# A one-layer decoder on eight cores: copies of transposed tiles two tiles later, and three sets of weights loaded one stage earlier

### Which function is being tuned?

```python
h = rms_norm(x, norm_mix_g[l])
proj = h @ w_in[l]
da_q, da_k, da_v, ml_q, ml_k, ml_v, ml_if, ml_o, mg = jnp.split(proj, SPLIT_POINTS, axis=-1)
a_out = diff_attention(da_q, da_k, da_v, lam[l], lam_init, da_norm_g[l])
...
m_out = mlstm(ml_qc, ml_kc, ml_v, if_pre[..., :ML_HEADS], if_pre[..., ML_HEADS:], ml_o, ml_norm_g[l])
gate = jax.nn.sigmoid(mg + b_merge[l])
g_a, g_m = jnp.split(gate, [D_MODEL], axis=-1)
merged = g_a * (a_out @ w_branch_a[l]) + g_m * (m_out @ w_branch_m[l])
x = x + merged @ w_out[l]
hm = rms_norm(x, norm_mlp_g[l])
x = x + jnp.square(jax.nn.relu(hm @ w_ff1[l])) @ w_ff2[l]
...
return rms_norm(x, norm_final_g)
```

### What was edited?

Nothing is added to or taken from what is computed, and the instructions are the same but for the loads of w_out, which come in two halves.

- **Norm.** Four PSUM banks in place of two. The copy of tile i-2 stands behind the scale (ACT) or the multiplication (DVE) of tile i; PE's transposes of tile i wait for the copy of tile i-4 in place of i-2.
- **Out-projection.** DVE adds tile t+1 ahead of the multiplication of tile t, and copies tile t-2 (ACT too) in place of t-1. PE runs the first column half of tiles 0 and 1, then their second half, and from tile 2 on the transposes of t-2 behind the matmuls of t in place of t-1.
- **Loads.** Attention's first set of `Wd` gets a fourth tile; when the projections of head 6 are done it holds nothing live, and POOL loads the first `Wm` set there during head 7. The first half of w_out is loaded into that place in the last eighth of merge, when set 0 is no longer read. The other half follows after merge's barrier, and behind it on POOL's queue the first two `Wf` loads, into the place of `mT`, which merge was the last to read. The third `Wf` load stays behind the out-projection's barrier. `uT` moves to the place of `mgT`.

```diff
+        def copy_out(i):
+            e.wait_ge(n_tr.h, i + 1)
+            n_cpa.on(e.copy(out=hT[:, :, i * 128:(i + 1) * 128], in_=bankb(i % 4).rearrange("p (k t) -> p k t", k=8)))
...
             e.wait_ge(a_self.h, c)
             n_rs.on(e.activation(out=sc0[:, 4 * i + 2:4 * i + 3], in_=sc0[:, 4 * i + 1:4 * i + 2],
                                  func=AF.Exp, scale=-0.5))
-            if i % 2:
-                e.wait_ge(n_tr.h, i + 1)
-                n_cpa.on(e.copy(out=hT[:, :, i * 128:(i + 1) * 128],
-                                in_=bankb(i % 2).rearrange("p (k t) -> p k t", k=8)))
+            if i % 2 and i >= 3:
+                copy_out(i - 2)
+        copy_out(NT - 1)
 
     def norm_dve(e):
         e.wait_ge(cst_sp.h, 64)
...
+        def copy_out(i):
+            e.wait_ge(n_tr.h, i + 1)
+            n_cpv.on(e.tensor_copy(out=hT[:, :, i * 128:(i + 1) * 128], in_=bankb(i % 4).rearrange("p (k t) -> p k t", k=8)))
...
-            if i % 2 == 0:
-                e.wait_ge(n_tr.h, i + 1)
-                n_cpv.on(e.tensor_copy(out=hT[:, :, i * 128:(i + 1) * 128],
-                                       in_=bankb(i % 2).rearrange("p (k t) -> p k t", k=8)))
+            if i % 2 == 0 and i >= 2:
+                copy_out(i - 2)
+        copy_out(NT - 2)
...
-            if i >= 2 and i % 2 == 0:
-                e.wait_ge(n_cpv.h, i // 2)
-            if i >= 2 and i % 2 == 1:
-                e.wait_ge(n_cpa.h, i // 2)
+            if i >= 4 and i % 2 == 0:
+                e.wait_ge(n_cpv.h, i // 2 - 1)
+            if i >= 4 and i % 2 == 1:
+                e.wait_ge(n_cpa.h, i // 2 - 1)
...
-                ins = e.transpose(out=bankb(i % 2)[:, kc * 128:(kc + 1) * 128],
+                ins = e.transpose(out=bankb(i % 4)[:, kc * 128:(kc + 1) * 128],
...
+    W0 = TA.off
+    Wd0 = [TA.take([128, 8, 128], BF16) for _ in range(4)]
     Pb = [[TA.take([128, 512], BF16) for _ in range(2)] for _ in range(2)]
     maskb = TA.take([128, 8, 512], BF16)
-    Wd = [[TA.take([128, 8, 128], BF16) for _ in range(3)] for _ in range(2)]
+    Wd1 = [TA.take([128, 8, 128], BF16) for _ in range(3)]
+    Wd = [Wd0, Wd1]
+    wm_ld = [[sig('wm_ld%d%d' % (s, j)) for j in range(4)] for s in range(2)]
...
+    def load_wm(e, dc):
+        srcs = (wslice(C_MG + dc * 128, 128), wslice(C_MG + 1024 + dc * 128, 128), wsq(w_a, dc * 128, 128), wsq(w_m, dc * 128, 128))
+        for j in range(4):
+            wm_ld[dc % 2][j].on(e.dma_start(out=Wm[dc % 2][j], in_=srcs[j]), 16)
...
+        e.wait_ge(t_pj.h, 140)
+        load_wm(e, 0)
...
     TA = Arena(big, T0, TOT)
     mgT = TA.take([128, 8, S // 2], BF16)
-    Wm = [[TA.take([128, 8, 128], BF16) for _ in range(4)] for _ in range(2)]
+    TA = Arena(big, W0 + 8192, TOT)
+    Wm = [Wd0, [TA.take([128, 8, 128], BF16) for _ in range(4)]]
+    Wout = [Arena(big, W0 + 8192 * s, TOT).take([128, 8, 512], BF16) for s in range(2)]
+    wout_ld = [sig('wout_ld0'), sig('wout_ld1')]
-    wm_ld = [[sig('wm_ld%d%d' % (s, j)) for j in range(4)] for s in range(2)]
     def merge_pool(e):
-        def load_wm(dc):
-            srcs = (wslice(C_MG + dc * 128, 128), wslice(C_MG + 1024 + dc * 128, 128), wsq(w_a, dc * 128, 128), wsq(w_m, dc * 128, 128))
-            for j in range(4):
-                if dc >= 2:
-                    e.wait_ge(c_mm.h, 16 * (dc - 2) + 12 + j + 1)
-                wm_ld[dc % 2][j].on(e.dma_start(out=Wm[dc % 2][j], in_=srcs[j]), 16)
-
-        load_wm(0)
         for dc in range(8):
             if dc + 1 < 8:
-                load_wm(dc + 1)
+                if dc >= 1:
+                    e.wait_ge(c_mm.h, 16 * dc)
+                load_wm(e, dc + 1)
+            else:
+                e.wait_ge(c_mm.h, 16 * dc)
+                wout_ld[0].on(e.dma_start(out=Wout[0], in_=wsq(w_o, 0, 512)), 16)
             for m in range(4):
                 it = 4 * dc + m
                 e.wait_ge(c_t.h, 2 * it + 2)
...
-    TA = Arena(big, T0 + 32768, TOT)
-    Wout = TA.take([128, 8, 1024], BF16)
+    TA = Arena(big, W0 + 16384, TOT)
...
-    uT = Arena(big, R3, T0).take([128, 8, S // 2], BF16)
+    uT = Arena(big, T0, W0).take([128, 8, S // 2], BF16)
...
-        wout_ld.on(e.dma_start(out=Wout, in_=wsq(w_o, 0, 1024)), 16)
+        wout_ld[1].on(e.dma_start(out=Wout[1], in_=wsq(w_o, 512, 512)), 16)
+        for n in range(2):
+            load_wf(e, n)
...
                                   in_=hmb[t % 2][:, kc * 128:(kc + 1) * 128], identity=identb)
             o_tr.on(ins)
 
-        e.wait_ge(wout_ld.h, 16)
-        for t in range(NPAIR):
-            for half in range(2):
-                if t >= 2:
-                    e.wait_ge(o_x1.h, 2 * (t - 2) + half + 1)
-                for kc in range(8):
-                    ins = e.matmul(bank(2 * (t % 2) + half), lhsT=mgT[:, kc, t * 128:(t + 1) * 128],
-                                   rhs=Wout[:, kc, half * 512:(half + 1) * 512], start=(kc == 0), stop=(kc == 7))
-                o_mm.on(ins)
-            if t:
-                tr(t - 1)
+        def proj(t, half):
+            if t == 0:
+                e.wait_ge(wout_ld[half].h, 16)
+            if t >= 2:
+                e.wait_ge(o_x1.h, 2 * (t - 2) + half + 1)
+            for kc in range(8):
+                ins = e.matmul(bank(2 * (t % 2) + half), lhsT=mgT[:, kc, t * 128:(t + 1) * 128],
+                               rhs=Wout[half][:, kc, :], start=(kc == 0), stop=(kc == 7))
+            o_mm[half].on(ins)
+
+        proj(0, 0), proj(1, 0), proj(0, 1), proj(1, 1)
+        for t in range(2, NPAIR):
+            proj(t, 0), proj(t, 1)
+            tr(t - 2)
+        tr(NPAIR - 2)
         tr(NPAIR - 1)
 
     def outp_act(e):
...
-            if t:
-                cp(t - 1)
+            if t >= 2:
+                cp(t - 2)
...
                 e.wait_ge(o_tr.h, t + 1)
                 o_cpv.on(e.tensor_copy(out=hmT[:, :, t * 128:(t + 1) * 128], in_=bankb(4 + t % 2).rearrange("p (k t) -> p k t", k=8)))
 
-        for t in range(NPAIR):
+        def add(t):
+            e.wait_ge(x2_ld[t % 2].h, 16 * (t // 2 + 1))
             for half in range(2):
-                e.wait_ge(o_mm.h, 2 * t + half + 1)
-                if half == 0:
-                    e.wait_ge(x2_ld[t % 2].h, 16 * (t // 2 + 1))
+                e.wait_ge(o_mm[half].h, t + 1)
                 o_x1.on(e.tensor_tensor(out=x1[:, t, half * 512:(half + 1) * 512], in0=bank(2 * (t % 2) + half),
                                         in1=xin2[t % 2][:, half * 512:(half + 1) * 512], op=ALU.add))
+
+        add(0)
+        e.wait_ge(gA_ld.h, 48)
+        for t in range(NPAIR):
+            if t + 1 < NPAIR:
+                add(t + 1)
             e.wait_ge(o_x1.h, 2 * t + 2)
             e.wait_ge(o_rs.h, t + 1)
-            if t == 0:
-                e.wait_ge(gA_ld.h, 48)
             if t >= 2:
                 e.wait_ge(o_tr.h, t - 1)
             o_hm.on(e.scalar_tensor_tensor(out=hmb[t % 2], in0=x1[:, t, :], scalar=scw[:, 4 * t + 2:4 * t + 3], in1=gbcA,
                                            op0=ALU.mult, op1=ALU.mult))
-            if t:
-                cp(t - 1)
-        cp(NPAIR - 1)
-
-
-    TA = Arena(big, T0, TOT)
-    Wf = [TA.take([128, 8, 1024], BF16) for _ in range(3)]
+            if t >= 2:
+                cp(t - 2)
+        cp(NPAIR - 2)
+
+
+    TA = Arena(big, W0 + 16384, TOT)
+    Wf = [Arena(big, o, TOT).take([128, 8, 1024], BF16) for o in (R3, R3 + 16384, W0)]
     rl = [TA.take([128, 512], F32) for _ in range(2)]
     outt = [TA.take([128, 1024], F32) for _ in range(2)]
     junk5 = TA.take([128, 1024], BF16)
...
+    def load_wf(e, n):
...
     def mlp_pool(e):
...
-        for n in range(3):
-            load_wf(n)
+        load_wf(e, 2)
```

More of the change, by code:

```diff
@@ L1110, in mlp_sp @@
             out_st[t % 2].on(e.dma_start(out=out3[t], in_=outt[t % 2]), 16)
[L1112 to L1127 removed]
+    def load_wf(e, n):
+        g = n // 2
+        if n >= 3:
+            if n % 2 == 0:
+                e.wait_ge(f_2.h, 32 * ((n - 3) // 2) + 32)
+            else:
+                e.wait_ge(f_1.h, 32 * ((n - 3) // 2) + 32)
+        if n % 2 == 0:
+            src = w_1[:, g * 1024:(g + 1) * 1024].rearrange("(kc p) f -> p kc f", p=128)
+        else:
+            src = w_2[g * 1024:(g + 1) * 1024, :].rearrange("(fc p) d -> p fc d", p=128)
+        wf_ld[n % 3].on(e.dma_start(out=Wf[n % 3], in_=src), 16)
+    def mlp_pool(e):
+        load_wf(e, 2)
         for g in range(4):
@@ L1136, in mlp_pool @@
             if 2 * g + 3 < 8:
[L1137 removed]
+                load_wf(e, 2 * g + 3)
             if 2 * g + 4 < 8:
[L1139 removed]
+                load_wf(e, 2 * g + 4)
     def mlp_pe(e):
```

17 lines of the change are left out of this document (1 added, 16 removed).

### What does the profiler show before the change?

One profiled execution on the slowest core, in us unless ns is written; L12 is line 12 of the kernel. 1 busy time (PEld: TensorE's weight loads), 2 busy tenths in 40 slices (PEclk: granted clock), 3 DMA queues, 4 the chain that ended last, 5 costly groups with the idle time before them and its releaser, 6 DMA issues.

```text
span 3089.6 us, 49311 instructions; the slowest of 8 cores (3069.7 to 3089.6 us)
## 1 busy us (share of the span) xinstructions
PE 2295.2 (74%) x15802; PEld 1303.0 (42%) x15802; DVE 1137.4 (37%) x2868; ACT 1294.9 (42%) x3165; POOL 256.9 (8%) x267
## 2 busy tenths in 40 slices
PE   1244665656656479797979788888889966999997
PEld 1121333333335346464645555555534422444443
DVE  3346666666665423232323141414112223112115
ACT  3412444443436064746474747474721122220123
POOL 0000000000000100000000000000023201341340
PEclk9976777777769789898989898989899988999999
DMA  5321001001000310100101010000044235213102
GB/s 148 82 28 12 9 5 18 4 1 18 1 1 2 43 11 2 11 9 4 12 1 12 1 12 1 2 1 2 1 42 41 28 99 109 51 28 55 28 1 109
DMA packets 96810, 80.98 MB, mean 26 GB/s; under 512 B 69608, under 2 KB 78312, under 8 KB 96424
## 3 DMA queue, kind: packets, MB, share of 16 engines
q0 software_dynamic: 86288, 41.31, 10.9%
q1 hardware_dynamic: 10272, 36.51, 3.9%
HBM read 110.73 MB, written 8.39 MB: 39 GB/s over the span
## 4 chain that ended last, share of the span: by engine, by line
PE 55%; DVE 21%; issue 10%; ACT 9%; DMA 3%; DVEq 1%; ACTq 0%; POOL 0%; SPq 0%; POOLq 0%
PE psum L774 10%; PE psum L759 9%; PE psum L1151 7%; PE psum L968 7%; PE psum L1162 7%; DVE big L597 4%; PE psum L824 4%; PE psum L762 4%; PE psum L809 2%; DVE big L568 1%; DVE big L906 1%; DVE big L908 1%; DVE big L233 1%; ACT big L487 1%; ACT big L489 1%
## 5 line engine op out<-in xcount | busy, mean ns | idle before, releaser
L852 ACT ACTIVATE big<-psum 128x512 bf16<-128x512 f32 (+3 forms) x1280 | 603.0, 534 | 417.2 <-PE psum L762 356.5
L774 PE MATMUL psum<-big 128*128 128x129 bf16 x4352 | 416.6, 231 | 164.7 <-ACT big L852 162.3
L774 PEld LDWEIGHTS psum<-big 128*128 128x128 bf16 x4352 | 324.2, 103 | 370.5 <-issue 243.5
L759 PE MATMUL psum<-big 128*128 128x512 bf16 x1280 | 443.2, 400 | 0.0
L380 PE MATMUL psum<-big 128*128 128x512 bf16 x512 | 212.1, 589 | 152.1 <-DVE big L568 152.1
L901 DVE RECIPROCAL big<-psum 128x1 f32<-128x1 f32 x128 | 20.5, 160 | 634.6 <-PE psum L774 634.6
L1151 PE MATMUL psum<-big 128*128 128x512 bf16 x1024 | 223.5, 381 | 19.3 <-DMA big<-w 19.3
L1162 PE MATMUL psum<-big 128*128 128x512 bf16 x1024 | 223.4, 379 | 17.4 <-DVE big L1191 8.8
L968 PE MATMUL psum<-big 128*128 128x512 bf16 x1024 | 222.9, 381 | 6.3 <-DMA big<-w_in 6.3
L1173 ACT ACTIVATE big<-psum 128x512 f32<-128x512 f32 x128 | 76.5, 598 | 338.0 <-PE psum L1151 334.0
L1191 DVE TENSOR_TENSOR big<-psum,big 128x512 f32<-128x512 f32 x128 | 87.0, 690 | 354.4 <-PE psum L1162 354.4
(11 more groups left out here) (163 smaller groups left out, 2690.8 us busy)
## 6 DMA issues: line engine op xcount, KB each, us to landing
big<-xl SPq DMA_DIRECT2D x8, 2048.0 KB, 10.1
big<-w POOLq DMA_DIRECT2D x8, 2048.0 KB, 13.9
big<-w_in POOLq DMA_DIRECT2D x48, 256.0 KB, 5.3
big<-xl SPq DMA_DIRECT2D x16, 512.0 KB, 3.6
out<-big SPq DMA_DIRECT2D x16, 512.0 KB, 2.6
big<-w_in POOLq DMA_DIRECT2D x8, 512.0 KB, 11.7
big<-vb SPq DMA_DIRECT2D x5, 512.0 KB, 5.7
big<-w_a POOLq DMA_DIRECT2D x8, 256.0 KB, 5.9
```

What stands on the lines that cost most here:

```text
L759: ins = e.matmul(bank(bk), lhsT=KTx[:, i * 128:(i + 1) * 128], rhs=QTx[:, m * 512:(m + 1) * 512], start=True, stop=(not general))
L774: ins = e.matmul(oreg(a, u), lhsT=Pb[a][i % 2][:, u * 128:(u + 1) * 128], rhs=Vg[:, i, 0:129], start=(i == 0 and (u == 0 or (u == 3 and a ...
L852: t_e.on(e.activation(out=Pb[a][i % 2][:, c0:512], in_=bank(2 * (i % 2) + a)[:, c0:512], func=AF.Exp, scale=0.125))
```

### What were the times without the change?

| | |
|---|---|
| median of three runs (lowest, highest) | 3094.42 us (3092.41, 3096.39) |
| the profiled execution | 3090.62 us |
| its span on the slowest core (core 5) | 3089.6 us |
| spans of the eight cores | 3069.7 to 3089.6 us |
| busy on that core: PE, PEld, DVE, ACT, POOL | 2295.2, 1303.0, 1137.4, 1294.9, 256.9 us |
| norm; mLSTM and attention; merge; out-projection; MLP | 158, 2099, 230, 109, 493 us |

### What did the forecast say?

It saw no engine bounding the norm but a ring of waits, a second ring in the out-projection, and PE waiting for weights at stage starts; 61 + 5 + 24 + 17 = 107 us saved, forecast 2987 us, range 2974 to 3010.

### Faster or slower?

Run time went down by 3.4%.

The changed kernel takes **2989.22 us** (median; the profiled execution 2988.59, span 2987.5 on core 4) against 3095.39 before on the same chip: 0.9663 of the time before, interval 0.9646 to 0.9679. The forecast was 2987, 0.965 of the 3094.42 it set out from. Disturbed executions, which came up with every kernel, are left out of all ratios.

What follows compares the result with a forecast made beforehand.

Steps and rivals of the forecast that it cites:

- the loads decide: Norm: a buffer of x comes round every 19.35 us against 17.0 for two groups on ACT; 61 us saved.
- square sums wait for x: Norm, a sign to look for: ACT's square sums wait for x at every group from the second on.
- x slows down: Norm, rival: loads of x running nearly without pause take 16.4 us; the norm saves 43, total 3005 us; chance 0.14.
- ACT is the bound: Norm, rival: loads of x take 7.75 us or less, so ACT's 8.5 decides; 69 saved, total 2979 us; chance 0.08.
- Merge and MLP: Starts of both stages: weights loaded early, so PE starts at the barrier; 5 us saved in merge, 17 in the MLP.
- I take 14, so 2502.1: Out-projection's start: w_out's half 1 lands 14 us after issue, at 2502.1 (ends 10.3 and 20.5); 9.7 us saved.
- It just fits: Out-projection: an `xin2` load beside the MLP weights lands after 5.7 us, within the 6.6 us available.
- xin2 comes late: Out-projection, rival: late `xin2` or other waits; at 12.3 a load 18 less, 6 saved; total 2999 to 3005; chance 0.10.
- if `xin2` holds up DVE: Out-projection: one of the signs that would show the forecast to be wrong.
- half 1 at 10.3: Out-projection: the upper end of that stage's term, 29 us saved if w_out's second half lands after 10.3 us.
- the stage saves 24: Out-projection: DMA engines take turns between queues, so SP's loads do not stand behind POOL's; PE bounds at 3.95 us per tile.
- The rival that would have made it slower: MLP: PE runs at its lower clock, 0.20 us more per matmul, up to 3397 us in all; chance 0.03.

Runs made afterwards that it cites:

- e4: The changed kernel with three buffers for x in the norm in place of two: 2983.53 us, 0.9637 of before.
- e9: The changed kernel with four PSUM banks kept in the norm but each copy directly behind its own tile: 3052.86 us in its profiled execution.
- e10: The changed kernel with the norm's new order of copies but only two PSUM banks: 0.9667 of before.
- e2: The changed kernel with the first two `Wf` loads moved back behind the out-projection's barrier: 2997.01 us, 0.9680 of before.
- e1: The kernel before with only the norm's change (four PSUM banks, copies two tiles later): 3024.11 us, 0.9773 of before.
- e8: The edits of e4, e5 and e6 together, plus attention's first weights issued before POOL's wait and DVE's clears before its gain-row wait: 2975.00 us, 0.9625.
- e5: The changed kernel with the out-projection's x loaded straight into `x1`, all 16 loads issued at the stage's start: 2988.89 us, 0.9686 of before.
- e6: The changed kernel with both halves of w_out loaded in merge, in the gain rows' place: 2975.76 us in its profiled execution, 0.9628 of before.

### Why was the prediction right, and where it was wrong?

**Norm: right, step by step.** 61 forecast, 61.3 measured. The step that set a group's 8.5 us on ACT against a buffer's 19.35 us and ended in "the loads decide" holds: two tiles take 4.16 on ACT (4.25 forecast), x lands after 8.6 to 10.6 us from the third load on (10.1 taken), and the stage ends at 96.95 (95.9). One sign was named too broadly: square sums wait for x at five of the seven groups after the first, not at every one. e4 shows the bound by removing it. The rivals "x slows down" and "ACT is the bound" fell, the second only as long as x has two buffers. e9 and e10 add what the trace alone did not say: PSUM banks had no part in it.

**Merge and MLP: right.** 4.2 against 5, and 16.9 against 17. (The first `Wm` set was loaded some 160 us ahead of its use, not 280; nothing hung on that.) The first two `Wf` pieces landed 33 and 51 us after their issue, in a stage of 94; e2 gives the MLP's wait back when they are not loaded early.

**Out-projection: the mechanism was right, its size was not.** 24 forecast, 13.9 measured on the slowest core (some 16 between the medians of the eight). Two steps failed, both on the DMA side. "I take 14, so 2502.1" for half 1: it took 17.9 on core 4. Equal shares with SP's transfers of the same core come near on the cores that start first (13.0 to 13.5) and on all eight without early `Wf` loads (13.0 to 14.8, e2). On the others, core 4 among them, it is 16.1 to 17.9, and the prediction has no term for what the `Wf` loads do there. And "It just fits" for `xin2`, on 5.7 us: it took 8.9 to 9.8 beside `Wf` (8.2 to 10.7 over the eight cores), in a slack of 6.6; without `Wf` it took 3.3 to 4.7 (e2). The row that I took, a single 512 KB transfer issued half a microsecond ahead of w_out, was too kind; the 12.3 that I kept as the rival's price was too harsh. The rival "xin2 comes late" came true in part, and with it a sign that the prediction had named ("if `xin2` holds up DVE"): it costs 6.35 us and not 18. One of its ends is off as well: half 1 at 10.3 would have saved 28 and not 29, by its own 24.4 and 3.7. The rest of the term stands: behind the weights a tile takes 3.90 us (3.95 forecast) with PE never waiting, and without them the stage takes 80.1 to 83.0 (e2), where I had 84.3.

On the one rule weighed there, from the Trainium skill, "DMA: Bandwidth & Descriptors", section "Queues, rings and completion order": the engines do go on serving SP's queue while POOL's 4 MB are on their way, as it says, for x did not wait for their end. Taking turns is no protection of the time, though: x took 9 us in place of 3.6, and I had drawn "the stage saves 24" from the rule without working out what a turn costs.

**mLSTM and attention: not foreseen.** I wrote that they "keep their instructions and their order" and gave them nothing; 5.8 us came off the slowest core, 2.6 of them in mLSTM (855.0 to 852.4) and 3.3 in attention (1244.1 to 1240.8). Before, one core of every pair ended 14 to 16 us behind the other. e1 puts the gain down to the norm's change, and so does e9, which has the rest of the change with the old norm: 2097.2 on its slowest core. A part of it shows in PE's wait for the first weights of attention; between the two slowest cores, core 5 before and core 4 after, it is only 1.4 us (33.3 to 31.9), since core 4 is still in step with core 5. Core 5 and core 4, a pair, before; then core 7 and core 6, a pair, of e4; then core 7 and core 6 of e1:

```profile
PE psum L793 <- DMA big<-w_in: 33.3, 1, 33.3
...
PE psum L793 <- DMA big<-w_in: 28.4, 1, 28.4
```

```profile
PE psum L812 <- DMA big<-w_in: 33.9, 1, 33.9
...
PE psum L812 <- DMA big<-w_in: 27.9, 1, 27.9
```

```profile
PE psum L801 <- DMA big<-w_in: 27.5, 1, 27.5
...
PE psum L801 <- DMA big<-w_in: 27.9, 1, 27.9
```

The two cores of these pairs enter attention 3.6, 1.0 and 8.5 us apart. Over the profiles of all kernels but e8, both cores of a pair that is 6 us or more apart wait 27.1 to 29.6 us (23 pairs), and where a pair is nearer its longer wait is 30.3 to 34.8 (21 pairs), without an exception. e9 and e10 differ only in the norm: with the old order (e9) the cores of each pair enter attention 0.1 to 4.1 us apart and the longer waits are 31.2 to 34.2, with the new one (e10) 7.7 to 8.9 apart and no wait is over 29.1. That fits the cores of a pair disturbing each other when they are in step, and a norm that, paced by its loads, sets most pairs out of step; in e4, paced by ACT, all eight left it within 1 us. No run set the step of two cores by itself, so the cause stays open, as does the rest of the 5.8 us.

**The clock.** The rival that would have made it slower did not come: in the MLP of the changed kernel's core 4 the granted clock is 0.51 for the first 5 us and 1.00 from there to 2900. e8 shows another lower level than the rival's, 0.81 and not 0.5, at a price of some 30 us on some cores, where the rival needed more than 107.

### What carries over to other kernels?

Where two engines wait for each other within a tile, look for an order in which neither waits for the tile that it has just handed over, before adding buffers: here the order gave all of the norm's 61 us and the extra banks none. A load moved ahead into an earlier stage is paid for by that stage's own loads: price each transfer that runs beside it at what sharing costs, here 9 us in place of 3.6 for 512 KB of x. Look at all cores before naming a cause: half of w_out took 17.9 us on the slowest core and 13.0 on another that had the same loads in the same queue. And once a wait is gone, ask what is late next, since two remedies for it (e5 and e6) may be worth something only together.
